# Two halves of the tokens at a normalization boundary: in turn, or alternating

## The chip, the cores and the metric

One core of one Trainium2 chip runs the whole program. The metric is device time of one execution in microseconds (us); lower is better. Engines are named as in the profile: PE is TensorE, DVE is VectorE, ACT is ScalarE, POOL is GpSimd, SP is SyncE. On the core they run their own instruction streams in order and meet through semaphores.

## The reference, cut to what matters

The program computes one token batch of 256 tokens by 1024 features through eleven stages (even mixer, cross attention, MLP, odd mixer, cross attention, MLP, a three-branch second block, two mixers and two expert layers of a third). Between stages stands the same piece of arithmetic; for the first two layers it is

```python
x = x + rms_norm(y, g[1])      # y: what the stage made
h = rms_norm(x, g[2])          # h: what the next stage reads
```

with

```python
def rms_norm(x, g):
    xf = x.astype(jnp.float32)
    y = xf * lax.rsqrt(jnp.mean(xf * xf, axis=-1, keepdims=True) + EPS)
    return (y * g.astype(jnp.float32)).astype(x.dtype)
```

So a boundary has two reductions over a token's 1024 features, one after the other: that of y, and that of the new x. Tokens are independent of each other.

## The kernel before, in words

The 256 tokens lie as two halves of 128 (t = 0 and t = 1, the partitions), and 1024 features as two pieces of 512 (piece i = 2t or 2t + 1). x stays in SBUF as x_tok. A stage ends in an accumulation on PE into PSUM banks 4 to 7, bank 4 + i for piece i. For its last tiles PE does all of half 0 first and then half 1 (`Accumulate.pe`, `OpenSum.tail`), so half 0 is complete some us ahead of half 1; `acc.half(t)` is the semaphore value of that.

`AddNormed` is the first line of the arithmetic. For half t, ACT squares the two pieces out of PSUM with a sum (L677; the squares themselves go into bank i, which nobody reads), DVE multiplies each piece by the gain row into work_tok (L703, "weighs" it), the two engines taking a bank each and then changing over. DVE adds the sums (L705), ACT takes the root (L681), DVE the reciprocal (L709), and DVE adds the scaled piece to x, twice (L714).

`Norm` is the second line. ACT squares the two pieces of x_tok (L610), DVE L629, ACT L599 and DVE L632 make the factor as above, and DVE scales the identity by it into diag (L634). PE then multiplies each of eight 128x128 blocks of x by diag (L592), which turns features onto partitions and scales them at once; two matrix passes stand in the trace for each such product in fp32. Half 0 waits also for the banks it writes (0 to 7) to be free, banks 2, 3, 6 and 7 of which are free only after half 1 of the AddNormed was squared and weighed. When both halves are in, ACT and DVE split each of eight feature tiles into a high and a low part (L620, L649), and the next stage's matmuls start (L532 to L534).

Between its two halves PE runs eight products of the identity with itself into an unused corner of bank 7 (L587). Nothing reads them. They stand in PE's stream behind half 0's blocks and ahead of its wait for half 1's diag.

`Norm` takes over the AddNormed ahead of it (`self.sums`, `joined`) and runs its two halves inside its own. The order in the streams of ACT and DVE is written out by hand: for each half first everything of AddNormed, then everything of Norm, then the next half. There are seven AddNormed; six are joined to a Norm in this way. The one ahead of the second block is not (`c.last_add = None` in `SecondBlock`), and runs alone. `AddPlain`, used in the third block, has no squares and no factor; it only adds.

Of the kernel before, what the change touches and what calls it, by code (L numbers as in the profile page):

```python
# [11 lines left out]
ALU = mybir.AluOpType  # L12
ACT = mybir.ActivationFunctionType
# [5 lines left out]
NT = S // P  # L19
D = 1024  # L20
# [12 lines left out]
EPS = 1e-6  # L33
# [519 lines left out]
class Norm:  # L553
# [42 lines left out]
    def act_root(self, A, t):  # L596
        x = self.c.stat[:, 12 + 2 * t:13 + 2 * t]
        A.wait_ge(*self.mean.at(t))
        A.activation(x, x, ACT.Sqrt).then_inc(self.root.sem, 1)  # L599

    def act(self, A):
        c = self.c
        for t in range(NT):
            if self.sums:
                self.sums.act_half(A, t)
            for i in (2 * t, 2 * t + 1):
                if i == 0 or self.ready[i] != self.ready[i - 1]:
                    A.wait_ge(*self.ready[i])
                at = slice((i % 2) * 512, (i % 2 + 1) * 512)
                A.activation(c.work[:, t, at], self.src[:, t, at], ACT.Square, scale=D ** -0.5,  # L610
                             accum_out=c.stat[:, 8 + i:9 + i]).then_inc(self.squared.sem, 1)
            self.act_root(A, t)
        for j in range(KT):
            high = self.dst[0][:, j, :]
            if self.gained:
                A.wait_ge(*self.gained.at(j))
                A.activation(high, self.whole[j % 4][:, :], ACT.Copy).then_inc(self.high.sem, 1)
            else:
                A.wait_ge(*self.turned.at(j))
                A.activation(high, c.ps[j][:, 0:S], ACT.Copy, scale=self.gain[:, j:j + 1]).then_inc(self.high.sem, 1)  # L620

    def dve(self, V):
        c = self.c
        v = c.v
        for t in range(NT):
            if self.sums:
                self.sums.dve_half(V, t)
            V.wait_ge(*self.squared.at(2 * t + 1))
            V.tensor_scalar(c.stat[:, 12 + 2 * t:13 + 2 * t], c.stat[:, 8 + 2 * t:9 + 2 * t], c.stat[:, 9 + 2 * t:10 + 2 * t],  # L629
                            EPS, ALU.add, ALU.add).then_inc(self.mean.sem, 1)  # L630
            V.wait_ge(*self.root.at(t))
            V.reciprocal(c.stat[:, 13 + 2 * t:14 + 2 * t], c.stat[:, 12 + 2 * t:13 + 2 * t]).then_inc(*v.tick())  # L632
            V.wait_ge(*v.last())
            V.tensor_scalar(c.diag[:, t, :], c.ident[:, :], c.stat[:, 13 + 2 * t:14 + 2 * t], None,  # L634
                            ALU.mult).then_inc(self.scaled.sem, 1)
        for j in range(KT):
            high, low = (d[:, j, :] for d in self.dst)
            ps, gain = c.ps[j][:, 0:S], self.gain[:, j:j + 1]
            if self.gained:
                V.wait_ge(*self.turned.at(j))  # L640
                if j >= 4:
                    V.wait_ge(*self.low.at(j - 4))
                V.tensor_scalar(self.whole[j % 4][:, :], ps, gain, self.add[:, j:j + 1], ALU.mult,
                                ALU.add).then_inc(self.gained.sem, 1)
                V.wait_ge(*self.high.at(j))
                V.tensor_tensor(low, self.whole[j % 4][:, :], high.bitcast(F32), ALU.subtract).then_inc(self.low.sem, 1)
            else:
                V.wait_ge(*self.high.at(j))
                V.scalar_tensor_tensor(low, ps, gain, high.bitcast(F32), ALU.mult, ALU.subtract).then_inc(self.low.sem, 1)  # L649


class AddNormed:
# [15 lines left out]
        c.x_ready = self.added.end()  # L668
        c.last_add = self

    def act_half(self, A, t):
        c = self.c
        for i in (2 * t, 2 * t + 1):
            if self.before[i]:
                A.wait_ge(*self.before[i])
            A.wait_ge(*(self.weighed.at(i ^ 1) if i % 2 else self.acc.half(t)))
            A.activation(c.ps[i][:, :], c.ps[4 + i][:, :], ACT.Square, scale=D ** -0.5,  # L677
                         accum_out=c.stat[:, i:i + 1]).then_inc(self.squared.sem, 1)
        x = c.stat[:, 4 + t:5 + t]
        A.wait_ge(*self.mean.at(t))  # L680
        A.activation(x, x, ACT.Sqrt).then_inc(self.root.sem, 1)  # L681

    def act(self, A):
        if not self.joined:
            for t in range(NT):
                self.act_half(A, t)

    def dve_row(self, V):

# [3 lines left out]
                V.tensor_tensor(self.c.row[:, at], self.c.row[:, at], self.gate[:, at], ALU.mult).then_inc(self.gated.sem, 1)  # L693
            V.wait_ge(*self.gated.end())

    def dve_half(self, V, t):
        c = self.c
        if t == 0:
            self.dve_row(V)
        for i in (2 * t + 1, 2 * t):  # L700
            at = slice((i % 2) * 512, (i % 2 + 1) * 512)
            V.wait_ge(*(self.acc.half(t) if i % 2 else self.squared.at(i)))
            V.tensor_tensor(c.work[:, t, at], c.ps[4 + i][:, :], c.row[:, at], ALU.mult).then_inc(self.weighed.sem, 1)  # L703
        V.wait_ge(*self.squared.at(2 * t + 1))
        V.tensor_scalar(c.stat[:, 4 + t:5 + t], c.stat[:, 2 * t:2 * t + 1], c.stat[:, 2 * t + 1:2 * t + 2], EPS, ALU.add,  # L705
                        ALU.add).then_inc(self.mean.sem, 1)
        V.wait_ge(*self.weighed.at(2 * t + 1))
        V.wait_ge(*self.root.at(t))
        V.reciprocal(c.stat[:, 6 + t:7 + t], c.stat[:, 4 + t:5 + t]).then_inc(*c.v.tick())  # L709
        V.wait_ge(*c.v.last())  # L710
        for i in (2 * t, 2 * t + 1):
            at = slice((i % 2) * 512, (i % 2 + 1) * 512)
            xs = c.x[:, t, at]
            V.scalar_tensor_tensor(xs, c.work[:, t, at], c.stat[:, 6 + t:7 + t], xs, ALU.mult,  # L714
                                   ALU.add).then_inc(self.added.sem, 1)

    def dve(self, V):
        if not self.joined:
            for t in range(NT):
                self.dve_half(V, t)  # L720


class AddPlain:
# [7 lines left out]
        c.x_ready = self.added.end()  # L731
        c.last_add = self

    def act_half(self, A, t):
        pass

    def dve_half(self, V, t):
        c = self.c
        if t == 0 and self.x_back:
            V.wait_ge(*self.x_back)  # L740
        V.wait_ge(*self.acc.half(t))
        for i in (2 * t, 2 * t + 1):
            xs = c.x[:, t, (i % 2) * 512:(i % 2 + 1) * 512]
            V.tensor_tensor(xs, xs, c.ps[4 + i][:, :], ALU.add).then_inc(self.added.sem, 1)

    def dve(self, V):
        if not self.joined:
            for t in range(NT):
                self.dve_half(V, t)


class Proj:
# [3031 lines left out]
```

## Time and profile before

| | |
|---|---|
| median of 3 runs | 3910.53 us (3906.1 to 3911.32) |
| the profiled execution | 3909.07 us |
| its span in the trace | 3906.8 us |
| PE busy | 3429.4 us, 88% |
| DVE busy | 2416.9 us, 62% |
| ACT busy | 1849.3 us, 47% |
| mean granted clock of PE | 0.922 |

The span is from the first to the last instruction of the program; 2.3 us of the time of that execution lie around it. Busy shares are averages over stages of very different kinds. The granted clock is the share of PE's full clock that it was given; within one stretch it reads 1.00 or 0.50.

### The profile page before, as it was taken

Reading aid. Unit: us, or ns where it says so; the run is one execution under the profiler, and the core shown is the slowest. Engines: PE = TensorE matmul, PEld = TensorE weight load, DVE = VectorE, ACT = ScalarE, POOL = GpSimd, SP = SyncE. Lnnn points to the kernel's source line nnn. Section 1 sums busy time; section 2 is a strip of 40 time slices with the busy share of each in tenths; the row PEclk is TensorE's granted clock in tenths of the full one; section 3 lists DMA queues with packets and bytes.
Section 4 is the critical chain, followed back from the end, with each engine's and each line's share of the span. In section 5 each row is a group of like instructions: output and inputs, shape, how many; then the busy total and the mean of one; then the engine's idle time right before and its main releaser. Section 6 shows DMA issues by size and latency. Waiting matters only on the chain.

```text
span 3906.8 us, 64222 instructions
## 1 busy us (share of the span) xinstructions
PE 3429.4 (88%) x21816; PEld 3090.8 (79%) x21816; DVE 2416.9 (62%) x4962; ACT 1849.3 (47%) x3269; POOL 73.2 (2%) x113
## 2 busy tenths in 40 slices
PE   7668986799896989788799997999867999978999
PEld 6557974689895987777799996788746999977887
DVE  4454653456358963467567779666544578797665
ACT  3344342444252542353455558555534555576554
POOL 0200011000000000000000000000000000000000
PEclk9678995789897999999899999999978999999999
DMA  5123550235551545233355550555512555513554
GB/s 183 50 75 108 186 183 0 97 130 187 192 183 43 174 149 200 65 121 126 113 176 181 182 182 11 173 193 193 170 51 90 178 183 182 182 55 125 192 193 156
DMA packets 149527, 548.19 MB, mean 140 GB/s; under 512 B 16666, under 2 KB 16714, under 8 KB 148880
## 3 DMA queue, kind: packets, MB, share of 16 engines
q1 hardware_dynamic: 143136, 521.21, 40.6%
q0 software_dynamic: 6256, 25.12, 1.8%
q8 instruction: 92, 1.51, 0.2%
q14 instruction: 43, 0.35, 0.0%
HBM read 543.06 MB, written 3.20 MB: 140 GB/s over the span
## 4 chain that ended last, share of the span: by engine, by line
PE 49%; issue 34%; DVE 11%; ACT 4%; POOL 0%; DMA 0%; DVEq 0%; ACTq 0%; POOLq 0%
PE bank L532 13%; PE bank L533 13%; PE bank L534 13%; PE bank L1263 2%; DVE acc L2023 2%; DVE ring_low L464 2%; PE bank L1965 1%; ACT pw L1184 1%; PE bank L1254 1%; DVE stat L1217 1%; PE bank L2546 1%; DVE second_hot L3619 1%; DVE sx L1214 1%; PE bank L592 1%; ACT pt L1196 1%
## 5 line engine op out<-in xcount | busy, mean ns | idle before, releaser
L464 DVE TENSOR_TENSOR ring_low<-ring,ring_high 128x1024 fp32r<-128x1024 f32 x943 | 1144.9, 1223 | 567.6 <-ACT ring_high L458 561.9
L532 PE MATMUL bank<-h_feat_low,ring_high 128*128 128x256 f32 x4032 | 1154.6, 286 | 31.9 <-DVE ring_low L464 19.1
L533 PE MATMUL bank<-h_feat_high,ring_low 128*128 128x256 f32 x4032 | 1146.9, 284 | 0.0
L534 PE MATMUL bank<-h_feat_high,ring_high 128*128 128x256 f32 x4032 | 1146.8, 284 | 0.0
L458 ACT ACTIVATE ring_high<-ring 128x1024 fp32r<-128x1024 f32 x943 | 980.7, 1051 | 117.4 <-PE bank L534 107.7
L532 PEld LDWEIGHTS bank<-h_feat_low,ring_high 128*128 128x128 f32 x4032 | 780.2, 194 | 41.7 <-DVE ring_low L464 21.4
L533 PEld LDWEIGHTS bank<-h_feat_high,ring_low 128*128 128x128 f32 x4032 | 780.2, 194 | 2.7
L534 PEld LDWEIGHTS bank<-h_feat_high,ring_high 128*128 128x128 f32 x4032 | 779.8, 193 | 0.0
L532 PE MATMUL bank<-ring_low,hid_high 128*128 128x512 f32 x1280 | 500.1, 391 | 5.3 <-DVE hid_low L3650 4.4
L533 PE MATMUL bank<-ring_high,hid_low 128*128 128x512 f32 x1280 | 500.1, 391 | 0.0
L534 PE MATMUL bank<-ring_high,hid_high 128*128 128x512 f32 x1280 | 499.4, 390 | 0.0
L532 PEld LDWEIGHTS bank<-ring_low,hid_high 128*128 128x128 f32 x1280 | 241.4, 189 | 55.1 <-issue 6.4
L534 PEld LDWEIGHTS bank<-ring_high,hid_high 128*128 128x128 f32 x1280 | 241.1, 188 | 50.4
L533 PEld LDWEIGHTS bank<-ring_high,hid_low 128*128 128x128 f32 x1280 | 241.1, 188 | 48.0
L3504 ACT ACTIVATE hid_high<-H 128x256 fp32r (+1 forms) x256 | 106.3, 417 | 342.9 <-PE bank L534 337.4
L3476 ACT ACTIVATE H<-bank 128x256 f32 x256 | 98.3, 384 | 303.4 <-PE bank L534 303.0
L3650 DVE TENSOR_TENSOR hid_low<-H,hid_high 128x256 fp32r<-128x256 f32 x256 | 108.7, 425 | 164.7 <-ACT hid_high L3504 164.7
L3426 PE MATMUL bank<-first_hot_gated,second_hot 128*128 128x128 f32 x1024 | 148.9, 292 | 49.5 <-DVE second_hot L3619 43.7
L3426 PEld LDWEIGHTS bank<-first_hot_gated,second_hot 128*128 128x128 f32 x1024 | 127.1, 196 | 71.4 <-issue 59.8
L3491 ACT ACTIVATE first_hot_gated<-first_hot,selT 128x128 f32<-128x128 bf16 x512 | 166.9, 399 | 26.4 <-DVE first_hot L3614 24.9
L1184 ACT ACTIVATE pw<-sx,stat 128x256 f32<-128x256 f32 x112 | 56.0, 500 | 240.3 <-DVE stat L1222 240.3
L1791 ACT ACTIVATE made<-bank 128x256 f32<-128x256 f32 x64 | 24.6, 385 | 211.0 <-PE bank L534 211.0
(553 smaller groups left out, 4003.7 us busy)
## 6 DMA issues: line engine op xcount, KB each, us to landing
ring<-stream SPq DMA_DIRECT2D x994, 512.0 KB, 3.3
row<-rows POOLq DMA_DIRECT2D x16, 512.0 KB, 5.2
bias_c<-bias_by_distance POOLq DMA_DIRECT2D x1, 3072.0 KB, 14.5
mem<-mem POOLq DMA_DIRECT2D x2, 1024.0 KB, 5.4
x_kept<-x_tok POOLq DMA_DIRECT2D x2, 1024.0 KB, 6.1
x_tok<-x_kept POOLq DMA_DIRECT2D x2, 1024.0 KB, 6.5
bias_a<-bias_by_distance POOLq DMA_DIRECT2D x1, 1536.0 KB, 8.8
x_tok<-x POOLq DMA_DIRECT2D x1, 1024.0 KB, 5.4
```

What stands on the lines that cost most here:

```text
L458: A.activation(self.high[:, g % HIGH, :], self.ring[:, g % RING, :], ACT.Copy).then_inc(self.rounded, 1)
L464: V.tensor_tensor(self.low[:, g % RING, :], self.ring[:, g % RING, :], self.high[:, g % HIGH, :].bitcast(F32), ALU.subtract).then_inc(self ...
L532: T.matmul(out, lh, rl, start=start, stop=False, **kw)
L533: T.matmul(out, ll, rh, start=False, stop=False, **kw)
L534: return T.matmul(out, lh, rh, start=False, stop=stop, **kw)
L1184: A.activation(weights[:, i, :], src[:, i, :], ACT.Exp, bias=st[:, 2 + i:3 + i], scale=1.0 if self.sx else self.scale, accum_out=st[:, 4 + ...
L1263: ins = T.matmul(ps[:, t * n:(t + 1) * n], pT[:, k, t * P:(t + 1) * P], v_of(u, k), start=k == 0, stop=k == NT - 1)
L3426: ins = T.matmul(view(c.ps[b], k, [[self.GROUP, P]]), self.hot2[b % self.SETS][:, k, :], self.gated[b % self.SETS][:, k, :], start=True, s ...
L3476: A.activation(out, c.ps[k % 4][:, 0:S], ACT.Gelu_apprx_tanh).then_inc(self.gelu.sem, 1)
L3491: ins = A.activation(self.gated[b % self.SETS][:, k, :], self.hot1[b % self.SETS][:, :, k], ACT.Copy, scale=self.sel[2][:, part(i, BANKS * ...
L3504: A.activation(self.hid[0][:, k % 4, :], src, ACT.Copy).then_inc(self.high.sem, 1)
L3650: V.tensor_tensor(self.hid[1][:, k % 4, :], src, self.hid[0][:, k % 4, :].bitcast(F32), ALU.subtract).then_inc(self.low.sem, 1)
```

## The change

ACT's and DVE's streams at a joined boundary are put in another order; no arithmetic, no instruction and no PE instruction is added or taken away. `act_half` is cut into `act_squares` and `act_root`, `dve_half` into `dve_weigh` and `dve_add`, and `Norm` calls these in this order:

```diff
     def act(self, A):
+
         c = self.c
-        for t in range(NT):
-            if self.sums:
-                self.sums.act_half(A, t)
-            for i in (2 * t, 2 * t + 1):
...
-            self.act_root(A, t)
+        if self.sums:
+            self.sums.act_squares(A, 0)
+            self.sums.act_root(A, 0)
+        self.act_squares(A, 0)
+        if self.sums:
+            self.sums.act_squares(A, 1)
+        self.act_root(A, 0)
+        if self.sums:
+            self.sums.act_root(A, 1)
+        self.act_squares(A, 1)
+        self.act_root(A, 1)
```

```diff
     def dve(self, V):
         c = self.c
-        v = c.v
-        for t in range(NT):
-            if self.sums:
-                self.sums.dve_half(V, t)
...
+        if self.sums:
+            self.sums.dve_weigh(V, 0)
+            self.sums.dve_add(V, 0)
+            self.sums.dve_weigh(V, 1)
+        self.dve_diag(V, 0)
+        if self.sums:
+            self.sums.dve_add(V, 1)
+        self.dve_diag(V, 1)
```

`dve_diag(V, t)` is the three instructions L629, L632 and L634 with their waits, as they were; `dve_weigh` is L703 twice (with `dve_row` ahead for t = 0); `dve_add` is L705, L709 and L714 twice. For a Norm without sums, and for one joined to an `AddPlain` (whose squares, root and weigh are empty), the order comes out as before.

## Rows read from the trace of the kernel before

**Rows 1.** The page: busy time by engine; PE's granted clock in 40 slices.
```profile
PE 3429.4 (88%) x21816; PEld 3090.8 (79%) x21816; DVE 2416.9 (62%) x4962; ACT 1849.3 (47%) x3269; POOL 73.2 (2%) x113
...
PEclk9678995789897999999899999999978999999999
```

**Rows 2.** Chain of work that ended last, first boundary: start, length, what.
```profile
265.44 0.22 DVE work_stat L629
...
266.12 0.28 DVE diag L634
...
267.10 0.70 ACT bank L677 x2
...
267.82 0.22 DVE work_stat L705
...
271.46 0.30 DVE diag L634
```

**Rows 3.** Timeline, ACT and DVE, first boundary: start, length, engine, line.
```profile
264.56 0.19 ACT L610 ACTIVATION_READ_ACCUMULATOR work_tok<-x_tok 128x1 f32 x1
...
264.68 0.63 ACT L610 ACTIVATE work_tok<-x_tok 128x512 f32<-128x512 f32 x1
...
265.22 0.19 ACT L610 ACTIVATION_READ_ACCUMULATOR work_tok<-x_tok 128x1 f32 x1
...
265.80 0.58 ACT L677 ACTIVATE bank<-bank 128x512 f32<-128x512 f32 x1
...
266.31 0.18 ACT L677 ACTIVATION_READ_ACCUMULATOR bank<-bank 128x1 f32 x1
266.32 1.28 DVE L703 TENSOR_TENSOR work_tok<-bank,row 128x512 f32<-128x512 f32 x2
```

**Rows 4.** Timeline of PE, first to sixth boundary; in brackets idle time before.
```profile
264.67 0.39 PE L534 MATMUL bank<-ring_high,split_high 128*128 128x512 f32 x1
266.46 2.31 PE L592 MATMUL bank<-diag,x_tok 128*128 128x128 f32 x16 [1.40 <-DVE diag L634]
268.61 1.95 PE L587 MATMUL bank<-ident 128*128 128x128 f32 x16
271.80 2.05 PE L592 MATMUL bank<-diag,x_tok 128*128 128x128 f32 x16 [1.24 <-DVE diag L634]
...
336.74 3.47 PE L592 MATMUL bank<-diag,x_tok 128*128 128x128 f32 x16 [3.90 <-DVE diag L634]
340.05 1.95 PE L587 MATMUL bank<-ident 128*128 128x128 f32 x16
...
532.05 3.78 PE L592 MATMUL bank<-diag,x_tok 128*128 128x128 f32 x16 [3.15 <-DVE diag L634]
535.63 2.95 PE L587 MATMUL bank<-ident 128*128 128x128 f32 x16
538.42 1.95 PE L592 MATMUL bank<-diag,x_tok 128*128 128x128 f32 x16
...
731.84 3.40 PE L592 MATMUL bank<-diag,x_tok 128*128 128x128 f32 x16 [2.54 <-DVE diag L634]
...
804.12 3.59 PE L592 MATMUL bank<-diag,x_tok 128*128 128x128 f32 x16 [3.86 <-DVE diag L634]
...
1748.74 3.16 PE L592 MATMUL bank<-diag,x_tok 128*128 128x128 f32 x16 [2.40 <-DVE diag L634]
```

**Rows 5.** Windows, PE alone, boundaries two to six: length, busy (instructions), PEclk, DMA.
```profile
336.40:339.70 3.30, 2.96 (x14) 0.50 0.09 36
...
531.00:537.70 6.70, 5.65 (x26) 0.50 0.29 79
...
732.30:735.60 3.30, 3.30 (x18) 0.50 0.28 113
...
804.00:807.30 3.30, 3.17 (x15) 0.50 0.11 43
...
1749.50:1752.80 3.30, 3.30 (x18) 0.50 0.17 65
```

More of the change, by code:

```diff
@@ L599, in act_root, with act_squares @@
         A.activation(x, x, ACT.Sqrt).then_inc(self.root.sem, 1)
+    def act_squares(self, A, t):
+        c = self.c
+        for i in (2 * t, 2 * t + 1):
+            if i == 0 or self.ready[i] != self.ready[i - 1]:
+                A.wait_ge(*self.ready[i])
+            at = slice((i % 2) * 512, (i % 2 + 1) * 512)
+            A.activation(c.work[:, t, at], self.src[:, t, at], ACT.Square, scale=D ** -0.5,
+                         accum_out=c.stat[:, 8 + i:9 + i]).then_inc(self.squared.sem, 1)
     def act(self, A):
         c = self.c
-        for t in range(NT):
-            if self.sums:
-                self.sums.act_half(A, t)
-            for i in (2 * t, 2 * t + 1):
[L607 to L611, printed above, removed]
-            self.act_root(A, t)
+        if self.sums:
[9 more added lines that the diff above has]
+        self.act_root(A, 1)
         for j in range(KT):
@@ L620, in act, with dve_diag @@
                 A.activation(high, c.ps[j][:, 0:S], ACT.Copy, scale=self.gain[:, j:j + 1]).then_inc(self.high.sem, 1)
+    def dve_diag(self, V, t):
+        c, v = self.c, self.c.v
+        V.wait_ge(*self.squared.at(2 * t + 1))
+        V.tensor_scalar(c.stat[:, 12 + 2 * t:13 + 2 * t], c.stat[:, 8 + 2 * t:9 + 2 * t], c.stat[:, 9 + 2 * t:10 + 2 * t],
+                        EPS, ALU.add, ALU.add).then_inc(self.mean.sem, 1)
+        V.wait_ge(*self.root.at(t))
+        V.reciprocal(c.stat[:, 13 + 2 * t:14 + 2 * t], c.stat[:, 12 + 2 * t:13 + 2 * t]).then_inc(*v.tick())
+        V.wait_ge(*v.last())
+        V.tensor_scalar(c.diag[:, t, :], c.ident[:, :], c.stat[:, 13 + 2 * t:14 + 2 * t], None,
+                        ALU.mult).then_inc(self.scaled.sem, 1)
     def dve(self, V):
         c = self.c
-        v = c.v
-        for t in range(NT):
-            if self.sums:
-                self.sums.dve_half(V, t)
[L628 to L635, printed above, removed]
+        if self.sums:
[6 more added lines that the diff above has]
+        self.dve_diag(V, 1)
         for j in range(KT):
@@ L669, in __init__, with act_squares @@
         c.last_add = self
-    def act_half(self, A, t):
+    def act_squares(self, A, t):
         c = self.c
@@ L678, in act_half, with act_root @@
                          accum_out=c.stat[:, i:i + 1]).then_inc(self.squared.sem, 1)
-        x = c.stat[:, 4 + t:5 + t]
+    def act_root(self, A, t):
+        x = self.c.stat[:, 4 + t:5 + t]
         A.wait_ge(*self.mean.at(t))
@@ L685, in act @@
             for t in range(NT):
-                self.act_half(A, t)
+                self.act_squares(A, t)
+                self.act_root(A, t)
     def dve_row(self, V):
@@ L694, in dve_row, with dve_weigh @@
             V.wait_ge(*self.gated.end())
-    def dve_half(self, V, t):
+    def dve_weigh(self, V, t):
         c = self.c
@@ L703, in dve_half, with dve_add @@
             V.tensor_tensor(c.work[:, t, at], c.ps[4 + i][:, :], c.row[:, at], ALU.mult).then_inc(self.weighed.sem, 1)
+    def dve_add(self, V, t):
+        c = self.c
         V.wait_ge(*self.squared.at(2 * t + 1))
@@ L719, in dve @@
             for t in range(NT):
-                self.dve_half(V, t)
+                self.dve_weigh(V, t)
+                self.dve_add(V, t)
 class AddPlain:
@@ L732, in __init__, with act_squares, act_root, dve_weigh @@
         c.last_add = self
-    def act_half(self, A, t):
+    def act_squares(self, A, t):
         pass
-    def dve_half(self, V, t):
+    def act_root(self, A, t):
+        pass
+    def dve_weigh(self, V, t):
+        pass
+    def dve_add(self, V, t):
         c = self.c
@@ L748, in dve @@
             for t in range(NT):
-                self.dve_half(V, t)
+                self.dve_add(V, t)
 class Proj:
```

## The prediction, made before the change was run

> **What bounds the kernel now.** I read the page first: PE is busy 88% of the span, DVE 62%, ACT 47%, and no slice is bound by one engine alone [rows 1]. A change in the order of ACT and DVE can only matter where PE waits for them, so the next view is the chain of waits at a boundary. Between the last matmul of the stage, which starts at 264.67, and the next stage's matmuls, PE has only the small products of `Norm`, and waits twice for a diag, 1.40 and 1.24 us [rows 4]. The chain there is one thread that changes between ACT and DVE: factor of half 0 (265.44 to 266.40), then weigh and square half 1 (to 267.82), then its factor, its add, its squares, its second factor, diag at 271.46 [rows 2]. The next stage needs both halves, so half 1's diag sets the boundary's end. PE starts half 1's blocks at 271.80, 0.34 us after that diag starts, and 5.34 us after it started half 0's (266.46) [rows 4]. By the code six boundaries are of this kind, and PE's rows have all six [rows 4]. I take the first one's chain of ACT and DVE for all: the same instructions on the same shapes.
>
> Then I looked at what PE does inside those 5.34 us, because its stream isn't reordered: 16 passes of half 0's blocks and 16 dummy passes, both ahead of half 1's blocks. And at its clock: at boundaries two to six there is a stretch in which only half the clock is granted, that is 1.2 instead of 2.4 GHz; at the first there is none [rows 4, 5].
>
> **The change, part by part.** Nothing is added or removed; three things move. All times below are on boundary one's clock.
>
> ACT. After the second accumulator read of half 0 (starts 265.22) it now goes straight on to square half 1. One such read starts 0.12 us ahead of the next square (264.56 to 264.68), so the square starts at 265.34 instead of 265.80 [rows 3]. Square start to the end of its read is 0.69 (265.80 to 266.31 + 0.18): half 1's first sum is in at 266.03, the second square starts 0.12 after the first read's start, at 265.97, and its sum is in at 266.66. The wait for half 1 of the stage costs nothing: the last matmul starts at 264.67 and lasts 0.39, so it is over 0.2 us ahead. At other boundaries more.
>
> DVE. The first weigh of half 1 fits behind the adds of half 0, while ACT squares x. The second needs ACT's first square, so it starts at about 266.07. Two weighs take 1.28, one alone 0.68 (the length to the chain's next piece agrees), so the next instruction can issue 0.60 later, at 266.68 [rows 3]. Only then comes half 0's factor, which had been ready since 265.44. This is what is queued behind the added wait, and PE waits for it: L629 to diag took 0.68 (265.44 to 266.12) [rows 2], so half 0's diag starts at 267.36, not 266.12: **1.25 us later**, taken as 1.26 with the issue gaps. Diag to next DVE instruction was 0.20 (266.12 to 266.32), so half 1's L705 starts at 267.57 or 267.58 instead of 267.82 [rows 2, 3]. **Half 1's own chain is 0.24 us earlier**, and from there on it is as it was. The 1.7 us between diag and L705 (266.12 to 267.82) were to be hidden; all but 0.24 comes back, as half 0's factor now stands in half 1's way. Bounds for this term: 0 (the gaps eat it) to 0.5 (ACT's earlier start, 265.80 to 265.34, in full).
>
> PE. Its start on half 0 moves by 1.26 and its start on half 1 may move by -0.24, so 3.84 us are left of 5.34 for the same 32 passes. At full clock they need less: a merged row overstates a run by the last pass, which overlaps (at boundary three dummies from 535.63 are listed to 538.58, half 1 starts at 538.42, so 0.16). 1.95 - 0.16 for the dummies and 2.05 - 0.16 for the blocks is 3.68 [rows 4], 0.115 a pass: hidden, by 0.16. At half clock they don't fit: 16 passes took 532.05 to 535.63, 0.224 each, in a stretch at 0.50 throughout [rows 4, 5]. In a low stretch of c us, 4.46c passes are made, and the whole work takes c + 0.115 (32 - 4.46c). Boundary three shows that this can bind already: half 1's blocks were due at 532.05 + 5.34 = 537.39 and started at 538.42, 1.03 late behind the dummies.
>
> Now boundary by boundary. New start of half 0 is the old plus 1.26; the fall of the clock stays where it was, as it comes before PE's start, and PE was idle longer now, not shorter. Each has two ends: the clock returns where it did, or one more stretch as long as the usual one (3.3 plus a tenth at its edges, [rows 5]) is added, because PE has started later in the first. Net change of half 1's start = work - 3.84 - 0.24, never under -0.24:
> - one: starts at 267.72, idle before 2.66. No fall: -0.24. A full low stretch: work 5.33, +1.25.
> - two: 338.00, low until 339.8 or 343.2. +0.5 or +2.1.
> - three: 533.31, low until 537.7 (it was long already). Work 5.84, less the 1.03 that it lost before: +0.7.
> - four: 733.10, low until 735.7 or 739.1. +0.9 or +2.5.
> - five: 805.38, low until 807.4 or 810.8. +0.6 or +2.2.
> - six: 1750.00, low until 1752.9 or 1756.3. +1.0 or +2.7.
>
> Sum of the low ends 3.5, of the high ends 11.5 us. Which? Boundary three is the row to judge by: there PE started 1.05 us after the fall and the clock stayed low for 6.7; at two and five it started 0.3 and 0.1 after, and the low stretch was 3.3 [rows 4, 5]. In the changed kernel boundaries two and five start 1.6 and 1.4 after the fall: high ends. Four starts 0.8 after: between, 1.7. Six starts 0.5 after: low end. At one, idle times of 2.40 and 2.54 did bring a fall elsewhere [rows 4] and 1.40 did not; half of each, 0.5. Together 0.5 + 2.1 + 0.7 + 1.7 + 2.2 + 1.0 = 8.2. These places are of one execution; in another the falls may sit otherwise, so I take the middle of the two sums (7.5) and 8.2 with a small discount for falls avoided, **7 us slower**. Everything after half 1's blocks follows them (ACT and DVE idle for them there), and nothing later absorbs it.
>
> The Trainium skill, TensorE: Matmul & The Clock Gate, in "What's actually happening", says that the activity monitor is free-running and doesn't start with the kernel, so that the same kernel shows the change of clock at other places from run to run. One trace can't show that; by it the sum is the mean of both ends at each boundary, 7.5 us, and not the 8.2 of the nearest rows.
>
> The profiled execution took 3909.07 us, 1.5 under the median of the three. The working gives 3909.07 + 7 = 3916.1 for it, and 3910.53 + 7 = 3917.5 for the median, which is what I predict. From no change a measurement tells about 0.2% here, 7.8 us.
>
> **Rivals.**
> - *The dummies stay hidden* (the other side): PE's 32 passes finish within 3.84 us and half 1's 0.24 counts: 6 x -0.24 = -1.4 us, 3909. It decides at a low stretch of 0.33 us or less inside the 32 passes: c + 0.115 (32 - 4.46c) = 3.84. For it: boundary one ran at full clock throughout, and 3.68 fits. Against it: five of six had low stretches, with shorter idle time before.
> - *Loss of several low stretches*: PE's late work also leaves half 1's 16 blocks at half clock, or the next stage's first matmuls. 16 x (0.224 - 0.115) = 1.7 more per boundary, six times 10: 3927. For it: boundary six would run nearly to the high end. Against: half 1's blocks come after more than 3.8 us of unbroken work, and at all rows of half 1 the clock was back (1.95 or 2.05 for 16).
> - *The halves overlap as the change says*: half 0's factor finds DVE free before the second weigh, and 1.7 us less is seen by half 1 at each of six: -10 us, 3900. Against it is DVE's order of instructions, in which half 0's L629 stands behind both weighs.
>
> **How the numbers follow.** Forecast (dummies on the path, 3.5 to 11.5 slower) 0.66; hidden dummies 0.16; further low stretches 0.13; full overlap 0.05. The range is 3909 to 3925: from the hidden case to most of the way to the third, with some us for the median of a few runs. Faster by over 0.2% has the overlap case and a little drift, 0.07. Slower by over 0.2% is the third case and the upper part of the forecast (over 7.8 of 3.5 to 11.5, a bit under half): 0.13 + 0.27 = 0.40. Within 0.2%: 0.53.
>
> **What would show it.** On DVE the order weigh, L629, L705 with half 0's diag 1.26 us after where it was relative to the adds; the distance of the two diags at 3.84 instead of 5.34. On PE no pause between L587's dummies and half 1's L592: if there is a wait for diag there, the step on PE is wrong and the rival of hidden dummies holds. Low stretches of the clock that begin ahead of half 0's blocks and reach into or past the dummies. ACT without a wait between its squares of x and its square of half 1. If half 0's diag is not late, my reading of DVE's queue is wrong; if it is late and PE's clock is 1.00 throughout, the price of the clock is.

## The result: 0.22% slower, and the profile after

Over 20 runs of each on the same chips the changed kernel took 3916.4 us (median), the kernel before 3906.85. The ratio is 1.0022 with a 95% interval of 1.0015 to 1.0029, that is 8.6 us slower (5.9 to 11.3); the two medians differ by 9.5. Run again in a later set beside other kernels (`after_again` below) it had 1.0026 (1.0016 to 1.0036). The forecast was 7 us slower.

The page of the changed kernel, busy time by engine and PE's granted clock, against [rows 1]:

```profile
PE 3440.1 (88%) x21816; PEld 3097.0 (79%) x21816; DVE 2416.0 (62%) x4962; ACT 1849.0 (47%) x3269; POOL 72.6 (2%) x113
...
PEclk9778995789896999999899999999968999999999
```

The counts are the same, ACT and DVE are as busy as before, and PE is 10.7 us more busy with the same instructions: it ran some of them at a lower clock. That number alone does not say where: 6.9 of the 10.7 lie in one stretch of the third block, shown below, where no line was moved (in `after_again`, the same kernel once more, PE is busy for 3429.8 us, as in the kernel before).

First boundary, ACT and DVE, timeline of the changed kernel (start, length, engine, line; L607 is x squared, L695 the stage's sum squared, L724 the weigh, L636 to L641 the factor and diag, L729 AddNormed's mean), against [rows 2, 3]:

```profile
263.54 0.18 ACT L607 ACTIVATION_READ_ACCUMULATOR work_tok<-x_tok 128x1 f32 x1
263.63 0.58 ACT L695 ACTIVATE bank<-bank 128x512 f32<-128x512 f32 x1
...
263.42 0.69 DVE L724 TENSOR_TENSOR work_tok<-bank,row 128x512 f32<-128x512 f32 x1 [0.45 <-PE bank L534]
264.36 0.69 DVE L724 TENSOR_TENSOR work_tok<-bank,row 128x512 f32<-128x512 f32 x1 [0.25 <-ACT bank L695]
264.97 0.20 DVE L636 TENSOR_SCALAR work_stat<-work_stat 128x1 f32<-128x1 f32 x1
265.44 0.16 DVE L639 RECIPROCAL work_stat<-work_stat 128x1 f32<-128x1 f32 x1 [0.27 <-ACT work_stat L599]
265.64 0.28 DVE L641 TENSOR_SCALAR diag<-ident,work_stat 128x128 f32<-128x128 f32 x1
265.84 0.21 DVE L729 TENSOR_SCALAR work_stat<-work_stat 128x1 f32<-128x1 f32 x1
...
269.47 0.29 DVE L641 TENSOR_SCALAR diag<-ident,work_stat 128x128 f32<-128x128 f32 x1
```

Half 0's factor (L636) stands behind the second weigh, and that one waits for ACT. The distance of the two diags is 3.83 us (265.64 to 269.47); it was 5.34. At the other boundaries it is 3.83 too, but 4.03 at the fourth (5.54 before).

PE in the same kernel, all six boundaries (L592 the blocks of a half, L587 the dummies), against [rows 4]:

```profile
262.99 0.39 PE L534 MATMUL bank<-ring_high,split_high 128*128 128x512 f32 x1
...
265.98 2.47 PE L592 MATMUL bank<-diag,x_tok 128*128 128x128 f32 x16 [2.60 <-DVE diag L641]
268.24 3.20 PE L587 MATMUL bank<-ident 128*128 128x128 f32 x16
271.28 1.95 PE L592 MATMUL bank<-diag,x_tok 128*128 128x128 f32 x16
...
337.31 3.78 PE L592 MATMUL bank<-diag,x_tok 128*128 128x128 f32 x16 [5.06 <-DVE diag L641]
...
343.46 1.95 PE L592 MATMUL bank<-diag,x_tok 128*128 128x128 f32 x16
...
534.54 3.78 PE L592 MATMUL bank<-diag,x_tok 128*128 128x128 f32 x16 [4.36 <-DVE diag L641]
...
541.05 1.95 PE L592 MATMUL bank<-diag,x_tok 128*128 128x128 f32 x16
...
735.72 3.78 PE L592 MATMUL bank<-diag,x_tok 128*128 128x128 f32 x16 [3.75 <-DVE diag L641]
739.30 3.20 PE L587 MATMUL bank<-ident 128*128 128x128 f32 x16
742.33 1.95 PE L592 MATMUL bank<-diag,x_tok 128*128 128x128 f32 x16
...
808.35 3.78 PE L592 MATMUL bank<-diag,x_tok 128*128 128x128 f32 x16 [5.08 <-DVE diag L641]
...
814.50 1.95 PE L592 MATMUL bank<-diag,x_tok 128*128 128x128 f32 x16
...
1756.14 3.44 PE L592 MATMUL bank<-diag,x_tok 128*128 128x128 f32 x16 [3.60 <-DVE diag L641]
...
1761.20 1.95 PE L592 MATMUL bank<-diag,x_tok 128*128 128x128 f32 x16
```

The reader is to see two things. The rows of half 1's blocks have no bracket: PE no longer waits for half 1's diag, it comes out of the dummies straight into them, while in [rows 4] the row at 271.80 had waited 1.24. Half 1's blocks start 1.6 to 3.0 us after their diag does (0.34 where PE waits for it). And half 0's blocks now take 3.78 us at four of the six. The windows of PE from its start on half 0 to its start on half 1 say why (length, busy and passes, granted clock, DMA):

```profile
266.00:271.20 5.20, 5.20 (x32) 0.67 0.42 143
337.30:343.40 6.10, 6.09 (x32) 0.57 0.26 86
534.50:541.00 6.50, 6.46 (x32) 0.54 0.28 93
735.70:742.30 6.60, 6.58 (x32) 0.53 0.39 128
808.40:814.40 6.00, 6.00 (x32) 0.57 0.27 87
1756.10:1761.10 5.00, 4.96 (x32) 0.70 0.33 89
```

PE is busy from end to end with 32 passes, at half its clock for most of it, against [rows 5].

To put a number on the boundaries I took, in each trace, the time from the start of the stage's last matmul to three later starts: half 0's blocks, the next stage's first matmul, and its 48th (by then tiles and clock have settled), and summed them over the six. Kernel before: 19.6, 69.2 and 110.1 us. Changed: 26.8, 78.4 and 119.3. So half 0 is 7.2 later in sum, and the boundaries cost **9.2 us** more at the first matmul and at the 48th alike: nothing is given back within these 48 matmuls. By boundary at the first matmul: +1.1, +1.9, +1.4, +2.2, +1.9, +0.8.

The two profiled spans differ by 16.4 us (3906.8 and 3923.2), more than the medians. Up to the sixth boundary's last matmul (1745.94 and 1752.14) it is 6.2, which is 7.9 from the first boundary on less 1.7 won ahead of it; behind it 10.2, of which the sixth boundary is 0.8, the stage behind it 2.8, and most of the remaining 6.6 one stretch of the third block, where no line was moved. There the same 96 matmuls took 38.0 us in the kernel before,

```profile
2872.00:2910.00 38.00, 29.37 (x96) 19.66 (x95) 12.48 (x27) 11.68 (x27) 0.00 (x0) 0.63 0.00 1
```

43.5 us in the changed kernel, and 37.9 in the profiled execution of `after_again`, the same kernel once more (both PE alone):

```profile
2883.00:2926.50 43.50, 36.23 (x96) 0.50 0.00 1
...
2880.30:2918.20 37.90, 29.43 (x96) 0.64 0.00 1
```

So this stretch is no part of the change: one execution had half the clock for longer. `after_again` has a span of 3914.9, 8.1 over the kernel before, and the same sums at the boundaries. But the rest of its program isn't equal to that of the kernel before either. With PE's matmuls laid beside each other one by one, the pieces outside the six boundaries differ by up to 4.2 us (4.2 less ahead of the first boundary, 2.4 more ahead of the sixth, 2.8 more behind it, among others), and come to 1.0 us less together. That the 9.2 of the boundaries is near the 8.6 of the times owes something to these pieces cancelling.

### The profile page after: what moved, and what is told of

Its sections match the earlier page's. It is cut to its first block, busy times and chain, and to the rows that moved or that the text cites. A ratio compares the mean times of both kernels' runs of the same rounds, so it can differ in the third digit from the quotient of the medians.

```text
span 3923.2 us, 64222 instructions
## 1 busy us (share of the span) xinstructions
PE 3440.1 (88%) x21816; PEld 3097.0 (79%) x21816; DVE 2416.0 (62%) x4962; ACT 1849.0 (47%) x3269; POOL 72.6 (2%) x113
## 4 chain that ended last, share of the span: by engine, by line
PE 49%; issue 34%; DVE 12%; ACT 4%; POOL 0%; DMA 0%; DVEq 0%; ACTq 0%; POOLq 0%
PE bank L532 13%; PE bank L533 13%; PE bank L534 13%; PE bank L1294 2%; DVE acc L2054 2%; DVE ring_low L464 2%; PE bank L1996 1%; ACT pw L1215 1%; PE bank L1285 1%; PE bank L592 1%; DVE stat L1248 1%; PE bank L2577 1%; DVE second_hot L3650 1%; DVE sx L1245 1%; ACT pt L1227 1%
```

## The experiments

My theory (A): PE's 32 passes between its two starts, 16 of them dummies, at the clock then granted, last longer than the 3.83 us between the diags, and that sets the end of the boundary. Rival B: PE's longer idle time costs in the blocks and the next stage, and the dummies are innocent. Rival C: something in the order of ACT and DVE that I misread. All were timed in five rounds, in three sets, each against the kernel before in the same set. The sums are of one profiled execution each. How far one can be trusted is seen on two pairs that have the same instructions up to the sixth boundary, `after_none` with `after_bare` and `one_none` with `one_bare`: five boundaries agree within 0.05 us, the sixth differs by 1.0 (10.68 and 9.64 to the first matmul) and by 1.4 (10.62 and 9.25). A difference of under 1.5 us between two sums is not told apart from this.

| kernel | ratio to before (95%) | sum to first | to 48th matmul |
|---|---|---|---|
| before | 1 | 69.2 | 110.1 |
| changed | 1.0022 (1.0015 to 1.0029) | 78.4 | 119.3 |
| after_again | 1.0026 (1.0016 to 1.0036) | 78.3 | 119.3 |
| after_none | 0.9987 (0.9979 to 0.9996) | 71.9 | 110.6 |
| before_none | 0.9998 (0.9989 to 1.0007) | 73.2 | 113.2 |
| after_16 | 1.0038 (1.0025 to 1.0051) | 86.7 | 127.3 |
| before_16 | 1.0003 (0.9993 to 1.0013) | 77.2 | 115.2 |
| after_pre | 0.9999 (0.9990 to 1.0008) | 67.6 | 109.2 |
| before_pre | 0.9992 (0.9983 to 1.0001) | 71.2 | 111.9 |
| one | 0.9997 (0.9988 to 1.0006) | 67.8 | 108.7 |
| one_none | 0.9991 (0.9982 to 1.0000) | 68.4 | 106.8 |
| one_bare | 0.9990 (0.9982 to 0.9999) | 66.9 | 106.2 |
| one_pre_bare | 1.0003 (0.9994 to 1.0011) | 69.4 | 110.5 |
| after_bare | 0.9977 (0.9966 to 0.9987) | 70.9 | 110.2 |

**Dummies taken out.** In both orders:

```diff
-            if t and self.sums:
+            if t and isinstance(self.sums, AddPlain):
                 for i in range(8):
                     T.matmul(c.ps[7][:, S:S + P], c.ident[:, :], c.ident[:, :], start=True, stop=True)
```

`after_none`, the changed order.

> The changed order, with the eight dummy products between the halves taken out at the six joined AddNormed boundaries (they stay at the AddPlain ones). Theory A (the dummies are on the path): 16 block passes take 3.6 us even at half clock, less than the 3.84 us between the two diags, so half 1's blocks start 0.24 us earlier than in the kernel before at each boundary. What is left is that these blocks may run at half clock (16 x 0.11 = 1.7 us). Time between 1.4 us under and 9 us over the kernel before, and 5 us or more under the changed kernel's +8.6. Rival B (the longer idle time of PE costs in the blocks and in the next stage, the dummies are innocent): stays at +8.6 or goes over it. Rival C (a change on ACT or DVE that I misread): stays at +8.6.

Measured: 0.9987, about 5 us faster than the kernel before; the changed kernel's loss is gone, about 14 us less by the ratios (1.0022 to 0.9987). The boundary sums account for 8.7 of these (119.3 to 110.6). PE at the first two boundaries of this kernel:

```profile
265.00 2.54 PE L592 MATMUL bank<-diag,x_tok 128*128 128x128 f32 x16 [2.59 <-DVE diag L641]
268.83 3.78 PE L592 MATMUL bank<-diag,x_tok 128*128 128x128 f32 x16 [1.30 <-DVE diag L641]
...
272.27 0.56 PE L532 MATMUL bank<-h_feat_low,ring_high 128*128 128x256 f32 x1
...
336.05 6.64 PE L592 MATMUL bank<-diag,x_tok 128*128 128x128 f32 x32 [5.07 <-DVE diag L641]
```

PE waits for half 1's diag again (1.30), the starts are 3.83 apart. But half 1's blocks now take 3.78 us where they took 2.05, at the second boundary both halves run into each other, and the next stage starts 10.25 us after the stage's last matmul instead of 8.94. Rivals B and C fall as explanations of the loss, as the idle time of PE and the order of ACT and DVE are those of the changed kernel (26.8 in sum to half 0 in both). A part of B stays true: the half clock costs in the blocks, so the 0.3 us that half 1's diag wins are not seen.

`before_none`, the order before.

> The kernel before with the same dummy products taken out. Theory A: boundary three gets its 1.0 us back, the others have nothing to gain, as the dummies end before half 1's diag; the blocks of half 1 may now come at half clock, up to 1.7 us each. Between -1 and +9 us of the kernel before. Rival B says the same. Rival C: no change.

Measured: 0.9998, no change that can be told. In the order before the dummies were hidden, as the forecast had it; the trace has 4.0 more to the first matmul (3.1 at the 48th), half 1's blocks at half clock. That is what the dummies are good for there, though the time shows nothing of it. Since the same removal is worth nothing here and about 14 us in the changed order, dummies as such are not what costs: it is their place on the path. Boundary three got back 0.7 us, not 1.0 (half 1's blocks start 9.90 us after the stage's last matmul in the kernel before, 9.17 here). The missing 0.3 is a slower diag:

```profile
534.39 0.59 DVE L634 TENSOR_SCALAR diag<-ident,work_stat 128x128 f32<-128x128 f32 x1
```

It takes 0.59 us there and 0.29 at the first boundary, so half 1 was due 5.63 us behind half 0 at this boundary and not 5.34.

**Dummies doubled** (`range(16 if isinstance(self.sums, AddNormed) else 8)`).

`after_16`.

> The changed order with the dummies doubled, sixteen products (32 passes) at the six joined boundaries. Theory A: 16 more passes at 0.115 us (full clock) to 0.224 (half) on the path, 1.8 to 3.6 at each: 11 to 21 us over the changed kernel, 20 to 30 over the kernel before. Rivals B and C: PE waits for half 1's diag anyway, no more than the changed kernel's +8.6, or less if the dummies bring the clock back.

Measured: 1.0038, 15 us over the kernel before (9.8 to 20); by the trace 8.0 over the changed kernel at the 48th matmul. The sign holds, and so does the refutation of B and C, which allowed no more than 8.6, if only just; the size was put too high. The 16 more passes cost 1.8 at the first boundary (10.00 to 11.78) and 1.9 at the second, but 0.6 and 0.5 at the third and fourth, where the clock came back earlier than in the changed kernel.

`before_16`.

> The kernel before with the dummies doubled. Theory A: 48 passes take 5.5 us at full clock against 5.34 us between the starts, and 1.4 to 1.9 us more at the boundaries with a low stretch: 6 to 11 us over the kernel before, clearly less than the doubling costs in the changed order. Rivals B and C: no change.

Measured: 1.0003, within noise of nothing, under all that was expected. The trace has the late start that theory A gives, 8.0 us in sum to the first matmul, for example at the second boundary, where half 1 was due 5.34 after half 0 and starts 7.07 after:

```profile
335.03 3.66 PE L592 MATMUL bank<-diag,x_tok 128*128 128x128 f32 x16 [3.86 <-DVE diag L634]
338.53 3.74 PE L587 MATMUL bank<-ident 128*128 128x128 f32 x32
342.10 1.95 PE L592 MATMUL bank<-diag,x_tok 128*128 128x128 f32 x16
```

By the 48th matmul 2.9 of the 8.0 is given back: at the second boundary the next stage's first 24 matmuls take 2.82 us here and 4.29 in the kernel before, whose clock was half there. The remaining 5.1 lies at the upper end of the time's interval (1.0013): the two don't contradict each other, but the time doesn't confirm the loss either. By the time alone this run came out as B and C had it.

**Dummies moved ahead of half 0's blocks**, into PE's wait, in bank 3:

```diff
+        if isinstance(self.sums, AddNormed):
+            if self.sums.before[3]:
+                T.wait_ge(*self.sums.before[3])
+            for i in range(12):
+                T.matmul(c.ps[3][:, S:S + P], c.ident[:, :], c.ident[:, :], start=True, stop=True)
...
+            if i == 3 and self.joined:
+                A.wait_ge(*self.squared.at(2))
-            A.activation(c.ps[i][:, :], c.ps[4 + i][:, :], ACT.Square, scale=D ** -0.5,
+            A.activation(c.ps[2 if i == 3 and self.joined else i][:, :], c.ps[4 + i][:, :], ACT.Square, scale=D ** -0.5,
```

`after_pre`.

> The changed order; at the six boundaries the eight dummy products between the halves are gone, and twelve stand ahead of half 0's blocks instead, in PE's wait for half 0's diag (into bank 3; ACT's square of piece 3 goes to bank 2 with one more wait, about 0.1 us). Theory A: the dummies cost nothing there (2.7 us in a wait of 2.6 to 5.1), the clock is full or back earlier for both halves' blocks, and half 1's blocks follow its diag: 2 to 8 us under the changed order without dummies, so 3895 to 3902. Rival B' (the half clock in the blocks isn't on the path, ACT's split is): the same as without dummies. If dummies as such disturb ACT or DVE: slower than without.

`before_pre`.

> The same move of the dummies in the order of the kernel before. Theory A: 1.0 us of boundary three, and the half clock of some blocks less; 1 to 6 us under the kernel before, and about 1.4 us over the changed order with the same dummies (6 x 0.24). Rival: the order of ACT and DVE itself is worth more, then the two differ by more than 4 us.

Measured: 0.9999 and 0.9992. The first boundary of `after_pre`:

```profile
264.95 2.84 PE L588 MATMUL bank<-ident 128*128 128x128 f32 x24
...
267.71 2.05 PE L597 MATMUL bank<-diag,x_tok 128*128 128x128 f32 x16
...
271.54 2.05 PE L597 MATMUL bank<-diag,x_tok 128*128 128x128 f32 x16 [1.78 <-DVE diag L646]
```

Both halves' blocks are at full clock and half 1 waits for its diag. Here alone the order is seen by itself: from the stage's last matmul to the next one's first 8.63 us against 8.94, the 0.3 that half 1's diag is earlier. In sum 67.6 against 69.2. The time shows none of it, and the expected 2 to 8 us under `after_none` did not come: a miss. It came out 0.12% over `after_none`, with intervals that overlap; that these dummies cost something of themselves is neither shown nor excluded. In the order before, half 1's blocks ran at half clock again for part or all of their time at five of the six, after a wait of 2.26 to 3.10 us, and the sums are over those of the kernel before (71.2 and 111.9); 0.9992 is 3 us under it, as expected, but the interval includes no gain. The 1.4 us that should have lain between the two are not seen: `before_pre` is the lower one, if anything.

**Only one weigh moved.** `dve_weigh` gets a third argument that picks pieces; ACT's order is that of the kernel before:

```diff
             self.sums.dve_add(V, 0)
-            self.sums.dve_weigh(V, 1)
+            self.sums.dve_weigh(V, 1, (3,))
         self.dve_diag(V, 0)
         if self.sums:
+            self.sums.dve_weigh(V, 1, (2,))
             self.sums.dve_add(V, 1)
```

`one`, with all dummies.

> Only the first weigh of half 1 ahead of half 0's factor, all dummies kept. Half 0's diag stays where it was, half 1's is 0.67 us earlier (0.3 at boundary one), so PE has 4.7 us between its starts for the 32 passes. Theory A (passes at the clock granted against the distance of the diags): full clock 3.7 fits, a low stretch of up to 2 us fits, one of 3.3 costs 0.6. Sum of the six from the last matmul of the stage to the 48th of the next: 1 to 4 us under the kernel before, time 0.3 to 4 us under it. Rival C (any weigh ahead of half 0's factor costs, dummies or not): slower than the kernel before by some us, as the changed kernel is.

`one_none`, without those at the six.

> The order of the kernel before, but the first weigh of half 1 (piece 3) stands ahead of half 0's factor on DVE, where DVE waits for ACT's squares of x; the second stays behind it. No dummies at the six boundaries. By the rows of before: DVE has 0.79 us idle there and the weigh takes 0.68, so half 0's diag is not late (0.36 at boundary one alone, where half 1 of the stage comes late), and ACT's second square no longer waits 0.61 for the weigh: half 1's diag 0.67 us earlier than in the kernel before at five boundaries and 0.3 at the first. That is 2 us more than the changed order gains: 3901 against the 3903.5 of the changed order without dummies. Rival (what counts is how late half 0's blocks are on PE, not half 1's diag): over 5 us under it.

Measured: 0.9997 and 0.9991. With all dummies kept this order loses nothing, against 1.0026 of the changed order in the same set, so weighing ahead of half 0's factor is not what costs (rival C); half 0's start is where it was (19.8 in sum). The passes do not fit the distance left as expected, though: the diags are 4.64 us apart (4.83 at the fourth), PE's two starts 5.08 to 6.52 at five of the six, without a wait ahead of half 1's blocks, and only at the first does PE wait for the diag (0.80). So most of what half 1's diag wins is lost behind the dummies again. Without them (`one_none`) half 1's blocks start 4.1 us earlier in sum. The traces have 1.4 and 3.3 us less than before at the 48th matmul, as expected (the 1.4 is no more than one trace leaves open), but the intervals of the times include no gain, or nearly. The rival of `one_none` (over 5 us under `after_none`) falls, but so does its own forecast of 2 us under `after_none`: it is 0.04% over it.

**No dummies at all**, also not at the three boundaries with `AddPlain`, and the last combination with the moved dummies:

`after_bare`.

> The changed order without any dummy products, also not at the three boundaries with AddPlain. There PE goes in the kernel before from half 0's blocks through the dummies into half 1's without a wait, so they are on the path: 1.8 us each at full clock, less what half 1's diag is late by itself. Theory A: 2 to 5 us under the changed order without dummies at the six. Rival: half 1's diag comes as late as the dummies end, no change.

`one_bare`.

> That order without any dummy products. By the sums at the six boundaries (3.3 us under the kernel before without the dummies there) and 1.4 us from the three AddPlain boundaries: 4 to 9 us under the kernel before, the best of those run, or equal to the changed order without any dummies (0.9977). Rival: the dummies serve the stages after, then slower than the order with them.

`one_pre_bare`.

> That order, no dummies between the halves anywhere, twelve dummy products in PE's wait ahead of half 0's blocks at the six. Half 0's wait is 1.7 us at boundary one, shorter than 24 passes (2.7 us), but half 1's diag is still 3 us off. Theory A: blocks at full clock more often, 0 to 3 us under the same order without them. If the clock falls again in the wait for half 1, as it did in the order of the kernel before with these dummies: no gain.

Measured: 0.9977, 0.9990 and 1.0003. The AddPlain boundaries have the same disease in the kernel before, at full clock. One of them there:

```profile
1912.32 2.03 PE L592 MATMUL bank<-diag,x_tok 128*128 128x128 f32 x16
1914.18 1.95 PE L587 MATMUL bank<-ident 128*128 128x128 f32 x16
```

and in `after_bare`:

```profile
1913.60 2.05 PE L589 MATMUL bank<-diag,x_tok 128*128 128x128 f32 x16 [1.28 <-DVE diag L638]
```

In the kernel before half 1's blocks follow the dummies at 1915.97 without a wait, 3.65 us after half 0's; without dummies they wait for their diag and start 3.31 after (1910.29 to 1913.60), at the other two 2.98 and 3.04 instead of 3.68 at both. From last to first matmul the three save 0.2, 0.6 and 0.5 us, 1.3 together. The 2 to 5 us under `after_none` that `after_bare` was put at come out in the time (4 us by the ratios, intervals overlapping), but the boundaries show only this 1.3; the 1.4 in the expectation of `one_bare` was read from this trace. `one_pre_bare` is the case where the clock fell again in half 1's wait: 69.4 and 110.5, no gain, as its expectation allows.

`after_bare` is the fastest that was run, 9 us under the kernel before (5.1 to 13.3) and about 18 under the changed kernel. Its sums at the six boundaries (70.9 and 110.2) and the 1.4 us at the other three don't account for 9 us; neither do those of `after_none` for its 5. Between it and `one_bare` the intervals overlap. So the cause of that gain is open; what is shown is that the dummies aren't worth their place: in no order was a kernel measurably slower without them.

**The changed kernel again.** `after_again`.

> The changed kernel itself, beside the others on one chip: 5 to 12 us over the kernel before, and the sum of the six boundaries to the 48th matmul of the next stage 6 to 12 us over it.

Measured: 1.0026 and 119.3, as expected.

## Why the prediction was right, by its steps

- *ACT's and DVE's order.* Half 0's diag was put 1.26 us later and half 1's 0.24 earlier. PE's idle time ahead of half 0's blocks grew by 1.20 at the first boundary (1.40 to 2.60) and by 1.16 to 1.22 at the others. From the last matmul half 1's diag came 6.48 us later (262.99 to 269.47) instead of 6.79 (264.67 to 271.46), 0.31 earlier, and 0.28 to 0.35 at the other five. The distance of the diags was put at 3.84 and was 3.83 (4.03 at the fourth, where one boundary's chain did not hold for all).
- *PE's passes.* The work between PE's two starts was worked out for two cases each. Measured, with the case that came in brackets: 5.30 (one, fall of the clock, 5.33), 6.15 (two, high end, 6.2), 6.51 (three, put at 5.84; its own formula gives 5.82), 6.61 (four, high end, 6.6), 6.15 (five, high end, 6.3), 5.06 (six, low end, 5.09). The price of a pass at either clock, read from rows of before, holds in all of them to 0.1 us. It is a little high, since 0.224 includes the slower first pass of a run (0.37): from the second on, passes start 0.213 us apart at half clock and 0.112 at full.
- *Where the clock falls.* "The fall of the clock stays where it was, as it comes before PE's start" is not what [rows 4, 5] show for boundaries four and six, where PE starts at 731.84 and 1748.74 and the low stretches begin about 732.30 and 1749.50. At boundary one of the changed kernel too it fell 1.5 us after PE's start. Counted from the stage's last matmul it did stay within 0.3 us at two, four, five and six. At three, the term that was most off, it came 3.9 us after that matmul and not 2.4, so the low stretch reached to 6.0 us behind PE's start where 4.4 had been assumed. The stretches of boundaries one and three in the changed kernel:

```profile
267.50:270.80 3.30, 3.30 (x17) 0.50 0.25 60
...
533.70:540.50 6.80, 5.96 (x28) 0.50 0.21 66
```

- *Which end.* Judged by how long after the fall PE started, two, five and six came as picked. Boundary one was given half a fall and had one, four a middle (1.7) and was at its high end (2.2).
- *The sum.* 8.2 by the nearest rows, cut to 7 on the ground that the falls move from run to run. The boundaries measure 9.2, the times 8.6. The cut was the weaker step: in the two profiled executions of the changed kernel each of the six boundaries agrees within 0.04 us, first and 48th matmul. Half 1's start moved by 1.2, 2.0, 1.4, 2.3, 2.0 and 0.9 us; picked were 0.5, 2.1, 0.7, 1.7, 2.2 and 1.0. The third boundary's old loss behind the dummies, put at 1.03, was 0.7.
- *Luck.* 3917.5 was forecast and 3916.4 measured, but two errors cancel in that: the three runs it starts from have a median of 3910.53, the twenty 3906.85, and the difference of 7 was 2.5 short of the 9.5 between the medians (1.6 short of the 8.6 of the ratio).
- *Nothing later absorbs it.* True for the changed kernel within the next stage's first 48 matmuls (9.2 at both marks), not as a rule: in `before_16` 2.9 of 8.0 was given back by a clock that was full when the next stage began.
- *Rivals.* "The dummies stay hidden" falls with the missing waits on L592, "the halves overlap as the change says" with the place of L636 behind the second L724. The third, half clock also in half 1's blocks, didn't come in the changed kernel (1.95 at all six), but it came as soon as the dummies were gone.

## What to carry to other kernels

When a chain is shortened between two uses of another engine, count what that engine does between them: filler that was free because of a wait is on the path once the wait is gone, and in this kernel it was dearest where PE had been idle for 3.6 us or more, with half the clock granted when it started again. An operation placed ahead of a factor that is ready, and made to wait for another engine, delays that factor by the whole wait; moving only the piece that needs no wait (`one`) cost nothing that could be measured. Test a filler by leaving it out before building on it.

## What the runs showed that I had not expected

Most falls of the clock repeat from execution to execution, counted from the program's own instructions. The prediction cited the Trainium skill, TensorE: Matmul & The Clock Gate, in "What's actually happening", for changes of the clock that sit elsewhere from run to run. In the two profiled executions of the changed kernel the six sums agree (78.4 and 78.3 us), though the kernel had reached the first boundary 1.3 us earlier in the second; at these places the traces don't show what the page says. At others they do: the sixth boundary differs by 1.0 and 1.4 us in the two pairs named above the table, and one stretch of the third block took 5.6 us more in one of two executions of the changed kernel, at a granted clock of 0.50 and not 0.64. Why some places hold and others don't is open.

And keeping PE at full clock through a boundary was worth nothing that the times could tell: `after_pre` had the blocks of both halves at full clock at five of six boundaries and both of its sums lower than the kernel before, and its ratio is 0.9999.
